# A two-layer mixer and MoE trunk on one core: the order of router logits, shared expert and positions in layer 0

## What was changed

For layer 0 (four tiles, `nt > 2`) TensorE turns tiles 2 and 3 one after the other and gives their logits before any product of the shared expert. Gate and up of tiles 0 and 1, the down product of tile 0 and the positions follow; gate and up of tiles 2 and 3 and the down product of tile 1 stand behind the positions. ScalarE's program empties the down product of tile i - 2 ahead of gate and up of tile i. Layer 1 has two tiles and takes the other branch, which is as it was.

```diff
@@ TensorE @@
                 if nt > 2:
                     h_turn(2)
-                    shared_gate_up(0)
                     h_turn(3)
                     logits(2)
                     logits(3)
+                    shared_gate_up(0)
                     shared_gate_up(1)
-                    shared_gate_up(2)
                     shared_down(0)
                     positions()
+                    shared_gate_up(2)
                     shared_gate_up(3)
                     shared_down(1)
                 else:
@@ ScalarE @@
                 for i in range(2):
                     gate_up_out(i)
                 for i in range(2, nt):
+                    shared_out(i - 2)
                     gate_up_out(i)
-                    shared_out(i - 2)
                 for i in range(nt - 2, nt):
                     shared_out(i)
```

## The computation

```python
def moe_ffn(h, p):
    scores = jax.nn.sigmoid((h @ p['router_w']).astype(jnp.float32))
    sel = scores + p['router_bias'].astype(jnp.float32)
    ...                                   # best 4 of 8 groups, then the best 6 experts of a token
    counts = jnp.bincount(flat_e, length=N_EXPERTS)
    ...                                   # each token's place within its expert
    acc, _ = lax.scan(expert_block, ...)  # routed experts, weighted by their gates
    shared = swiglu(h, p['sh_w_gate'], p['sh_w_up'], p['sh_w_down'])
    return (acc[:T] + shared.astype(jnp.float32)).astype(h.dtype)
```

## The kernel as it stood

| | |
|---|---|
| median of 3 runs | 2276.37 us |
| lowest and highest | 2271.18 and 2276.42 us |
| span of the profiled execution | 2278.5 us |
| TensorE busy, share of the span | 1911.9 us, 84% |
| VectorE busy | 766.6 us, 34% |
| ScalarE busy | 359.6 us, 16% |
| GpSimd busy | 404.8 us, 18% |
| mean granted TensorE clock | 0.922 |
| layer 0, experts (775 to 1230 us): DMA share | 0.97 |

### Profiler output for the unedited kernel

How to read it: one execution, slowest core, us unless ns; L and a number is a source line. 1 busy time by engine, 2 the same in 40 slices (tenths; PEclk the granted TensorE clock), 3 DMA queues, 4 the chain that set the end, 5 groups by cost and what they waited for, 6 DMA issues and landing times.

```text
span 2278.5 us, 41320 instructions
## 1 busy us (share of the span) xinstructions
PE 1911.9 (84%) x15973; PEld 1113.7 (49%) x15973; DVE 766.6 (34%) x1642; ACT 359.6 (16%) x796; POOL 404.8 (18%) x601
## 2 busy tenths in 40 slices
PE   5998898888989998989895889788879888888782
PEld 3444566664564444444442455566554444444441
DVE  4102366745561111111112823566471111111114
ACT  0002332321211111111110013232111111111110
POOL 0000001100022322232231000011012323233321
PEclk9999899998979999999997898899869999999996
DMA  9884010003069999999996720100348999999994
GB/s 378 333 335 134 1 47 3 12 18 138 19 249 397 416 415 407 404 398 395 397 395 232 288 94 1 47 3 13 117 169 328 415 415 414 409 408 402 399 394 164
DMA packets 136381, 569.65 MB, mean 250 GB/s; under 512 B 24932, under 2 KB 35284, under 8 KB 102336
## 3 DMA queue, kind: packets, MB, share of 16 engines
q1 hardware_dynamic: 113472, 530.03, 59.1%
q0 software_dynamic: 22784, 37.83, 4.5%
HBM read 563.99 MB, written 42.55 MB: 266 GB/s over the span
## 4 chain that ended last, share of the span: by engine, by line
PE 47%; DMA 24%; SPq 11%; DVE 11%; issue 3%; ACT 3%; POOL 0%; POOLq 0%; DVEq 0%; ACTq 0%; PEldq 0%
DMA arena<-in_exp_w_up_dram 20%; PE pb L893 7%; SPq L733 7%; PE pb L1393 7%; PE pb L1396 4%; SPq L736 4%; PE pb L1073 3%; DMA arena<-in_ada_w_dram 2%; PE pb L1412 2%; PE pb L835 2%; PE pb L958 1%; PE pb L1149 1%; PE pb L924 1%; PE pb L1307 1%; PE pb L969 1%
## 5 line engine op out<-in xcount | busy, mean ns | idle before, releaser
L1396 PE MATMUL pb<-arena 128*64 128x256 f32 x3520 | 423.3, 393 | 89.9 <-DMA arena<-in_exp_w_up_dram 89.3
L1396 PEld LDWEIGHTS pb<-arena 128*64 128x64 f32 x3520 | 268.1, 139 | 219.3 <-issue 109.6
L2327 DVE TENSOR_TENSOR arena<-arena,pb 128x128 f32<-128x128 f32 (+1 forms) x128 | 39.5, 308 | 658.8 <-ACT arena L1733 658.8
L1412 PE MATMUL pb<-arena 128*64 128x512 f32 x880 | 213.1, 604 | 1.6 <-DVE arena L2333 1.6
L893 PE MATMUL pb<-arena 128*128 128x464 f32 (+3 forms) x480 | 185.9, 545 | 3.4 <-ACT arena L1479 3.4
L1393 PE MATMUL pb<-arena 128*128 128x512 f32 x288 | 151.4, 685 | 38.3 <-DMA arena<-in_exp_w_up_dram 35.2
L1733 ACT ACTIVATE arena<-pb 128x128 f32<-128x128 f32 (+1 forms) x128 | 37.7, 295 | 910.9 <-PE pb L1396 706.6
L2317 DVE COPY arena<-pb 128x512 f32<-128x512 f32 x110 | 76.2, 693 | 202.5 <-PE pb L1412 202.5
L893 PEld LDWEIGHTS pb<-arena 128*128 128x128 f32 x480 | 91.6, 194 | 90.9 <-issue 80.2
L2372 POOL TENSOR_TENSOR arena<-arena 128x1 f32<-128x1 f32 (+4 forms) x42 | 31.6, 752 | 579.7 <-DVE arena L1765 317.4
L2430 POOL DMA_INDIRECT arena<-h_rows,arena x110 | 115.1, 1046 | 93.8 <-POOL arena L2423 92.9
(11 more groups left out here) (305 smaller groups left out, 2604.3 us busy)
## 6 DMA issues: line engine op xcount, KB each, us to landing
arena<-in_exp_w_gate_dram SPq DMA_DIRECT2D x128, 1024.0 KB, 13.5
arena<-in_exp_w_up_dram SPq DMA_DIRECT2D x128, 1024.0 KB, 25.2
arena<-in_exp_w_down_dram SPq DMA_DIRECT2D x128, 1024.0 KB, 25.0
arena<-in_ada_w_dram SPq DMA_DIRECT2D x40, 1024.0 KB, 8.0
arena<-y_rows SPq DMA_DIRECT2D x36, 512.0 KB, 6.9
arena<-mod_rows SPq DMA_DIRECT2D x17, 512.0 KB, 7.0
arena<-in_ada_w_dram SPq DMA_DIRECT2D x4, 2048.0 KB, 15.4
arena<-in_w_in_dram SPq DMA_DIRECT2D x4, 1920.0 KB, 16.8
```

Of the source, the lines that this page charges most:

```text
L1396: last = mm(pb[f * FEW:(f + 1) * FEW, 2 + j % 2, 0:FF], gT_few[:, j % 2, k, :], ring_gu[:, j, :, k, f * P:(f + 1) * P], start=(k == 0), st ...
L1412: last = mm(pb[c * FEW:(c + 1) * FEW, 5, :], aT_few[:, j % 2, k, :], w, start=(k == 0), stop=(k == 1))
```

## On the chip

The edit hardly moved the run time (+0.34%).

With the change the kernel takes 2282.73 us (median of 20 runs, 2276.34 to 2289.84) against 2276.29 us before (20 runs, 2270.00 to 2285.26). The ratio is 1.0034, with a 95% interval of 1.0022 to 1.0045: slower by 5 to 10 us.

The account below looks back on a forecast made before the run. TensorE was taken to bound the kernel where the change acts. Tables, downs and walk would start 1.5 to 6.5 us later, taken as 3.5: 2276.4 + 3.5 = 2280 us, range 2273 to 2286, same 0.76.

Parts of the forecast that it names:

- the earlier routing has nowhere to go: Before the tables: gate and up of tiles 2 and 3 and tile 1's down product keep TensorE busy, so one-hots wait.
- Logits through 5 us earlier, routing and positions 4 to 5 us earlier: Tile 3's turn and logits done near 598.5 instead of 603.75 at full clock; VectorE's routing and positions 4 to 5 us earlier.
- The gap is lost at half rate: Before tile 3's turn TensorE idles from 591.0 to 594.1: at least 3.1 us at clock 0.50, about 1.6 us full-rate work.
- the clock may return about ten microseconds late: After the gap before tile 3's turn: if the clock's return is delayed to about 604, another 5 us of work is lost.
- A shift of the stage reaches the end nearly one for one: The expert walk and its weight stream start from the phase's end, so a shift there reaches the kernel's end nearly fully.
- The two ways out: Tables 4 to 5 us sooner, 2272 us (faster 0.08); clock low through all gate and up, 2284 us (slower 0.16).

## Review

### Why the prediction was nearly right, and which term was too small

The main cause of the slowdown is a gap of 2.96 us in TensorE's work before the turn of tile 3, together with a low clock that lasts 13.6 us longer than before. With gate and up of tile 0 moved behind the logits, TensorE waits for VectorE to finish tile 3's modulated rows. The stage from tile 1's turn to the first expert grew from 91.79 to 98.96 us, by 7.17 us. When the same kernel got three useless products (4.27 us) in the gap, the stage fell to 94.16 us; when three of gate and up's own eight steps were put there, it fell to 91.64 us and the kernel's ratio to the kernel before to 1.0007 (0.9994 to 1.0020), from 1.0034.

- **TensorE bounds the stage, no work is removed, and the earlier routing has nowhere to go.** Right. The tables started with no idle time ahead of them, 60.2 us after tile 1's turn instead of 52.7, while VectorE waited 5.18 us for the positions and 4.99 us for the first table. Where the positions did come 6.0 us sooner than in the kernel before, in the kernel with gate and up split, the tables started no sooner (52.9 us).
- **Logits through 5 us earlier, routing and positions 4 to 5 us earlier.** Wrong in this kernel, as it was reckoned at the high clock. At 0.50 the turn took 1.97 us and the logits 6.93 us; the logits ended only 1.1 us sooner from the stage's start (20.6 against 21.7), the mask came 2.1 us sooner, and the positions 1.4 us later, because the down product of tile 0 stood in front of them.
- **The gap is lost at half rate, 1.6 us, and the clock may return about ten microseconds late, for another 5 us.** The mechanism was right and its size too small. The clock was back at 1.00 not 22 us after tile 1's turn (604 on the old time line) but 25.4 us after it, against 11.8 before: 13.6 us late. Worked out from that, with 1.5 us at 1.00 at the start of each: by 25.4 us the kernel before had done 1.5 + 10.3/2 + 13.6 = 20.3 us of full-rate work, the changed one 1.5 + (25.4 - 1.5 - 2.96)/2 = 12.0 us; 8.3 us are lost, where the prediction had at most 6.5. Rows confirm it: 3.2 us of idle time, 5.1 us of longer matmuls. Some 1.1 us came back in shorter waits behind, which the prediction didn't have. The text then took 3.5 us as likeliest, between with and without the late clock, though nothing in the old trace spoke for an early return: the old trace showed only one return from 0.50 here, after 10.3 us of unbroken work at that clock (the prediction's "some ten busy microseconds"), and the new gap interrupts that work.
- **A shift of the stage reaches the end nearly one for one.** Borne out by the medians as far as the scatter allows: 7.2 us in the stage, 6.4 us between the medians, 7.7 us by the ratio. The two profiled executions alone don't show it: 12.2 us apart at the end of the stage, 6.8 us at the end of the kernel.
- **The two ways out: 2272 us if something yields and the tables start 4 to 5 us sooner, 2284 us if the clock stays low through all of gate and up.** Nothing yielded. The slower one came nearer: in the changed kernel the clock stayed low through the first 5 us of 16.3 us of gate and up of tiles 0 and 1, not through all of it.
- **The time, 2280 us in a range of 2273 to 2286.** 2282.73 us lies inside, but the forecast was "within 0.3%", and the ratio of 1.0034 is just above that, with an interval (1.0022 to 1.0045) that reaches from below 0.3% to above it. The rise by the medians, 6.4 us, is nearly twice the 3.5 us of the forecast.

That the clock's late return comes from what stands in this place is shown, not only argued: the useless products add work, change no order, and bring the return from 25.4 to 11.8 us after tile 1's turn. Not shown is whether it is the idle time or the lack of dense work: the filler had 512 columns like gate and up, and no run filled the gap with light work such as turns or 64-column products. What sets the moment of the return wasn't tried either. The Trainium skill, in "TensorE: Matmul & The Clock Gate", Part 1, says: "the default state is throttled, and activity releases the throttle." The traces agree in direction: with the gap the clock was at 0.50 through it and for 13.5 us behind it, and with the gap filled it was back at 1.00 3.1 us after the filler began. But activity did not release it at once: without the gap TensorE worked 10.3 us without a break at 0.50 first.

The other parts of the change alone were no gain either. With gate and up of tile 0 kept between the turns and only the rest changed, TensorE ran out of work ahead of the positions and waited 5.40 us for the mask, with some 1.4 us of longer matmuls at the low clock behind it; that kernel took 1.0028 (1.0013 to 1.0044) of the time before. With only the turns and logits moved ahead of gate and up of tile 0 the ratio was 1.0026 (1.0012 to 1.0041) and the stage 100.94 us. Its stage is 2.0 us longer than with the whole change in one profiled execution of each: 1.1 us of waits ahead of and in the tables, which the changed order around the positions saves, and 0.9 us from the clock behind the tables, which isn't owed to the order. The timed ratios don't tell the two kernels apart.

### What to carry to other kernels

Work of an engine that bounds a stage isn't only load; where it stands between two waits it is also filler, so before moving it ask when the next operand is ready (here 2.96 us after TensorE was) and what remains to bridge that. A TensorE gap in a stretch at the low clock can cost more than its length: here 2.96 us of idle time became 7.2 us, and with useless dense matmuls in it the stage was 4.8 us shorter. Bringing a result forward helps only if its consumer is not queued behind work of the same engine.

### What the runs showed of the hardware that was not expected

- The granted clock stayed at 0.50 through long stretches of unbroken TensorE work: 10.3 us in the kernel before (583.7 to 594.0, 64-column logits, a turn and the first matmuls of gate and up), and 13.5 us in the kernel after when counted from the end of the gap (599.15 to about 612.7). From its fall to its return 10.2 to 10.3 us passed in each of the four kernels in which TensorE had work in this place (before, gate and up of tile 0 put back, useless products, gate and up split), and 23.9 us in each of the two with the gap.
- A matmul of 128x128 by 64 columns in fp32 took 3.68 us for 32 at 1.00 and 6.93 us at 0.50, a ratio of 1.9, so these small products feel the clock nearly in full. The table matmuls of 4 columns (bf16) don't: in the kernel before, 38 of them took 3.39 us at 1.00 and 48 took 4.00 us at 0.50, with weight loads busy all of that time, and all 256 took 22.6 to 23.0 us in each of the kernels. In their course the clock fell from 1.00 to 0.50 (at about 638.4 us), though TensorE was busy without a break from 634.9.
- Single executions scatter by several us outside of the changed stage: the six profiled kernels, the same up to there, reached its start between 580.34 and 587.25 us.
